# A decoder layer on eight cores: x, w_in, ada_w and the gate and up weights laid out by partition on the host

**Profiler page.** How to read it: one execution, slowest core, us unless ns; L and a number is a source line. 1 busy time by engine, 2 the same in 40 slices (tenths; PEclk the granted TensorE clock), 3 DMA queues, 4 the chain that set the end, 5 groups by cost and what they waited for, 6 DMA issues and landing times.

```text
span 845.2 us, 12938 instructions; the slowest of 8 cores (838.9 to 845.2 us)
## 1 busy us (share of the span) xinstructions
PE 776.4 (92%) x4278; PEld 395.6 (47%) x4360; DVE 445.7 (53%) x746; ACT 222.2 (26%) x391; POOL 323.0 (38%) x333
## 2 busy tenths in 40 slices
PE   0378998999999999999999999999999999999994
PEld 0344454555544545544554444444444444444672
DVE  0037445677588775557468853322113431278867
ACT  1021255345443455622531100011110001112320
POOL 4002223774565473312245500123230026546754
PEclk9679999999999999999999999999999999999998
DMA  8999996943201391258879930136362019875213
GB/s 169 175 156 207 161 235 116 203 92 76 70 26 54 122 132 68 72 92 109 105 95 153 152 51 0 57 69 100 51 100 25 1 28 153 104 90 110 92 76 124
DMA packets 108959, 85.98 MB, mean 102 GB/s; under 512 B 79712, under 2 KB 95328, under 8 KB 108896
## 3 DMA queue, kind: packets, MB, share of 16 engines
q0 software_dynamic: 94640, 39.33, 40.3%
q1 hardware_dynamic: 14256, 45.83, 16.9%
HBM read 116.08 MB, written 8.39 MB: 147 GB/s over the span
## 4 chain that ended last, share of the span: by engine, by line
PE 85%; DMA 5%; DVE 3%; issue 3%; POOL 2%; another core or an unknown queue 1%; ACT 0%; DVEq 0%; POOLq 0%; ACTq 0%
PE ps L644 35%; PE ps L671 18%; PE ps L386 9%; PE ps L395 8%; DMA arena<-w_in 5%; PE ps L464 5%; PE ps L403 3%; PE ps L471 2%; PE ps L378 1%; PE ps L504 1%; PE ps L530 1%; DVE arena L954 0%; PE ps L570 0%; PE ps L536 0%
## 5 line engine op out<-in xcount | busy, mean ns | idle before, releaser
L644 PE MATMUL ps<-arena 128*128 128x512 bf16 (+1 forms) x1492 | 307.3, 363 | 1.5
L644 PEld LDWEIGHTS ps<-arena 128*128 128x128 bf16 x1520 | 148.6, 98 | 155.6 <-issue 0.3
L671 PE MATMUL ps<-arena 128*128 128x512 bf16 x685 | 153.1, 379 | 2.5 <-DVE arena L1079 1.5
L1079 DVE TENSOR_TENSOR arena<-ps,arena 128x512 bf16<-128x512 f32 (+1 forms) x95 | 61.7, 651 | 163.8 <-PE ps L644 149.1
L830 ACT ACTIVATE arena<-ps 128x512 f32<-128x512 f32 (+1 forms) x95 | 53.3, 564 | 307.8 <-PE ps L644 307.8
L671 PEld LDWEIGHTS ps<-arena 128*128 128x128 bf16 x704 | 68.8, 98 | 83.3 <-issue 1.8
L386 PE MATMUL ps<-arena 128*128 128x512 bf16 x374 | 88.3, 383 | 6.2 <-DMA arena<-w_in 3.7
L1294 POOL TENSOR_TENSOR arena<-arena 128x1024 bf16<-128x1024 f32 x22 | 52.1, 2369 | 99.4 <-PE ps L671 99.2
L1229 POOL DMA_DIRECT2D arena<-w_gate x37 | 34.5, 933 | 141.6 <-PE ps L644 136.1
L395 PE MATMUL ps<-arena 128*128 128x512 bf16 x368 | 85.1, 379 | 0.9
L1125 DVE TENSOR_TENSOR arena<-ps,arena 128x512 f32<-128x512 f32 x64 | 43.5, 689 | 36.8 <-PE ps L671 36.7
(11 more groups left out here) (89 smaller groups left out, 804.4 us busy)
## 6 DMA issues: line engine op xcount, KB each, us to landing
arena<-x SPq DMA_DIRECT2D x32, 512.0 KB, 6.3
arena<-w_down SPq DMA_DIRECT2D x22, 512.0 KB, 4.2
arena<-w_gate POOLq DMA_DIRECT2D x37, 256.0 KB, 4.5
arena<-w_up POOLq DMA_DIRECT2D x37, 256.0 KB, 5.2
arena<-ada_w POOLq DMA_DIRECT2D x8, 1024.0 KB, 11.7
arena<-w_in POOLq DMA_DIRECT2D x7, 1024.0 KB, 67.8
out<-arena SPq DMA_DIRECT2D x14, 512.0 KB, 2.7
arena<-ada_w POOLq DMA_DIRECT2D x2, 2048.0 KB, 33.2
```

The lines of the kernel that those rows point to most:

```text
L644: ins = e.matmul(ps[pb + gu][:, 0:ncol], lhsT=wgu[w][:, gu, kc, :], rhs=h2T[b][:, kc, cs], start=(kc == 0), stop=(kc == 7))
L671: ins = e.matmul(ps[pb + half], lhsT=aT[:, tb, fi, t * 128:(t + 1) * 128], rhs=wd_s[:, fi, half * 512:(half + 1) * 512], start=(fi == 0), ...
L1079: e.tensor_tensor(out=aT[:, b, fi, cs], in0=ps[2 * (k % 2) + 1][:, 0:ncol], in1=sgate[k % 4][:, 0:ncol], op=ALU.mult).then_inc(s["dve_a"], 1)
```

**Timings so far.**

| what | us |
|---|---|
| median of 3 runs (lowest, highest) | 840.73 (840.55, 841.18) |
| the profiled execution's own time | 846.71 |
| its span on the slowest core (other cores) | 845.2 (838.9 to 840.5) |
| TensorE matmuls busy | 776.4 (92%) |
| VectorE / ScalarE / GpSimd busy | 445.7 / 222.2 / 323.0 |

**Computes.**

```python
mod = silu(c) @ ada_w + ada_b                  # 6 vectors of 1024
shift_m, scale_m, gate_m, shift_f, scale_f, gate_f = split(mod, 6)
h = x * (1.0 + scale_m) + shift_m
z = h @ w_in                                   # 1024 x 3584: conv c, x, b; q, k, v, gate
y_conv = b * short_conv(c * x_in)              # 3 taps along the sequence
y_ret = silu(g) * head_norm(retention(rotary(q), rotary(k), v))
x = layernorm(ALPHA * x + gate_m * (concat(y_conv, y_ret) @ w_out))
h = x * (1.0 + scale_f) + shift_f
x = layernorm(ALPHA * x + gate_f * ((silu(h @ w_gate) * (h @ w_up)) @ w_down))
```

**Change tried.** On the host, x is also given transposed (`x_l`: block, partition, eighth of the width, token), and ada_w, w_in and the pair w_gate, w_up are given so that what one partition receives lies in one piece. The loads take these; each x block is one transfer, each gate and up pair one transfer. The transposes of x on TensorE are gone, and hT is written from SBUF. Shift and scale for block 0 are loaded and formed in four pieces of 512 columns, the first w_in block in two halves, and its projection runs over the first half of the contraction for all four column groups, then the second. The load of x block 1 waits for w_in block 1 where it waited for block 2. Six small constants are one transfer; the float32 identity is loaded later. The projections of the convolution for blocks 8 to 11 stand at other places among the fillers. The diff, cut to its core:

```diff
-ADA_FIRST = [1, 0]
+ADA_FIRST = [2, 3, 0, 1]
...
-        F[n] = [[c[0]] + x(2, 4 * n - 8, 4 * n - 7), x(2, 4 * n - 7, 4 * n - 5), [c[1]] + x(2, 4 * n - 5, 4 * n - 4), ada(n - 1) + [c[2]]]
-    for n in (4, 5, 6, 7):
-        c = conv(4 + n)
-        F[n] = [[c[0]], [], [c[1]] + ada(n - 1), [c[2]]]
-    F[7][3] += x(3, 0, 2)
-    F[8] = [x(3, 2, 4), x(3, 4, 6), x(3, 6, 8) + ada(7), [("c1", 12)]]
+        F[n] = [[c[0]] + x(2, 4 * n - 8, 4 * n - 7), ada(n - 1) + x(2, 4 * n - 7, 4 * n - 5), [c[1]] + x(2, 4 * n - 5, 4 * n - 4), [c[2]]]
+    c = conv(8) + conv(9) + conv(10) + conv(11)
+    F[4] = [[c[0]], [], [c[1]] + ada(3), []]
+    F[5] = [[c[2]], [], [c[3]] + ada(4), [c[4]]]
+    F[6] = [[c[5]], [], [c[6]] + ada(5), []]
+    F[7] = [[c[7]], [], [c[8]] + ada(6), [c[9]]]
+    F[8] = [[c[10]] + x(3, 0, 2), x(3, 2, 4), [c[11]] + ada(7), [("c1", 12)]]
+    F[8][2] = [c[11]] + x(3, 4, 8) + ada(7)
...
-    adaw_d = din("ada_w", [D, 6 * D])
+    adaw_d = din("ada_w_l", [128, 12, 8, 512])
+    xT_d = din("x_l", [NB, 128, 8, 512])
-    win_d = din("w_in", [D, NIN])
+    win_d = din("w_in_l", [128, 7, 8, 512])
-    wg_d = din("w_gate", [D, DFF])
-    wu_d = din("w_up", [D, DFF])
+    wgu_d = din("w_gu_l", [NFC, 128, 2, 8, 128])
...
@@ TensorE @@
-            def x_group(dc, bk):
-                for t in range(4):
-                    ins = e.transpose(ps[bk][:, t * 128:(t + 1) * 128], xblk[:, t, dc * 128:(dc + 1) * 128], identf)
-                ins.then_inc(s["pe_x"], 1)
...
-            e.wait_ge(d_win[0], 16)
-            for cc in range(4):
-                proj_conv(0, cc, cc).then_inc(s["pe_c1"], 1)
+            for half in range(2):
+                e.wait_ge((d_win[0], s["d_win0b"])[half], 16)
+                e.wait_ge(s["act_h"], 2 * half + 2)
+                e.wait_ge(s["dve_h"], 2 * half + 2)
+                for cc in range(4):
+                    for kc in range(4 * half, 4 * half + 4):
+                        ins = e.matmul(ps[cc], lhsT=win[:, 0, kc, cc * 128:(cc + 1) * 128], rhs=hT[0][:, kc, :],
+                                       start=(kc == 0), stop=(kc == 7))
+                    if half == 1:
+                        ins.then_inc(s["pe_c1"], 1)
...
@@ ScalarE @@
-                e.wait_ge(s["pe_x"], g + 1)
-                e.activation(out=hT[tb % 2][:, dc, :], in_=ps[bk], func=AF.Identity,
+                e.wait_ge(d_x[tb // 2], 16 * (tb % 2 + 1))
+                if tb >= 2 and dc == 0:
+                    e.wait_ge(s["pe_vg"], 8 * (tb - 1))
+                e.activation(out=hT[tb % 2][:, dc, :], in_=xblk[:, dc, :], func=AF.Identity,
                              bias=modT[:, dc:dc + 1], scale=modT[:, 8 + dc:9 + dc]).then_inc(s["act_h"], 1)
...
@@ GpSimd @@
-            for i, blk in enumerate(ADA_FIRST):
-                e.dma_start(out=adab[i], in_=adaw_v[:, :, blk * 1024:(blk + 1) * 1024]).then_inc(d_ada[2 + i], 16)
-            for j in range(7):
-                e.dma_start(out=win[:, j, :, :], in_=win_v[:, :, j * 512:(j + 1) * 512]).then_inc(d_win[j], 16)
+            for i in range(2):
+                ada_load(adab[i], d_ada[2 + i], ADA_FIRST[i])
+            for i in range(2, 4):
+                ada_load(adab[i], d_ada[2 + i], ADA_FIRST[i])
+            e.dma_start(out=win[:, 0, 0:4, :], in_=win_d[:, 0, 0:4, :]).then_inc(d_win[0], 16)
+            e.dma_start(out=win[:, 0, 4:8, :], in_=win_d[:, 0, 4:8, :]).then_inc(s["d_win0b"], 16)
+            for j in range(1, 7):
+                win_load(j)
...
-                e.dma_start(out=wgu[w][:, 0, :, :], in_=wg_v[:, :, fc * 128:(fc + 1) * 128]).then_inc(d_wgu[w], 16)
-                e.dma_start(out=wgu[w][:, 1, :, :], in_=wu_v[:, :, fc * 128:(fc + 1) * 128]).then_inc(d_wgu[w], 16)
+                e.dma_start(out=wgu[w], in_=wgu_d[fc, :, :, :, :]).then_inc(d_wgu[w], 16)
...
@@ SyncE @@
-                for t in range(4):
-                    n = tb * 4 + t
-                    e.dma_start(out=xblk[:, t, :], in_=x_d[n * 128:(n + 1) * 128, :]).then_inc(s["d_x"], 16)
+                e.dma_start(out=xblk, in_=xT_d[tb, :, :, :]).then_inc(d_x[tb // 2], 16)
...
-            e.wait_ge(s["pe_x"], 8)
-            e.wait_ge(d_win[2], 16)
+            e.wait_ge(s["act_h"], 4)
+            e.wait_ge(s["dve_h"], 4)
+            e.wait_ge(d_win[1], 16)
             x_load(1)
```

More of the change, by code:

```diff
@@ L96, in filler_banks @@
 def filler_banks(items):
-    B = {("x", 16 + dc): dc % 4 for dc in range(8)}
-    B.update({("x", 24 + dc): dc for dc in range(4)})
-    B["c1", 4] = 0
+    B = {("c1", 4): 0}
     B.update({("h2", g): (2, 3, 2, 3, 0, 1, 2, 3)[g] for g in range(8)})
@@ L188, in build @@
     c_d = din("c_l", [128, 8])
-    adaw_d = din("ada_w", [D, 6 * D])
-    adabT_d = din("ada_bT", [128, 48])
+    adaw_d = din("ada_w_l", [128, 12, 8, 512])
+    xT_d = din("x_l", [NB, 128, 8, 512])
+    cst_d = din("consts", [128, 216])
     adabg_d = din("ada_bg", [2, D])
-    win_d = din("w_in", [D, NIN])
-    convw_d = din("convw_l", [128, 12])
+    win_d = din("w_in_l", [128, 7, 8, 512])
     wout_d = din("w_out", [D, D])
@@ L196, in build @@
     ln1b_d = din("ln1_b", [1, D])
-    ln1gT_d = din("ln1_gT", [128, 8])
-    ln1bT_d = din("ln1_bT", [128, 8])
-    wg_d = din("w_gate", [D, DFF])
-    wu_d = din("w_up", [D, DFF])
+    wgu_d = din("w_gu_l", [NFC, 128, 2, 8, 128])
     wd_d = din("w_down", [DFF, D])
@@ L205, in build @@
     identb_d = din("ident_b", [128, 128], BF16)
-    maskT_d = din("maskT", [128, 128])
-    dec_d = din("dec", [128, 12])
     rope_d = din("rope", [NB, 128, 768])
     out_d = nc.dram_tensor("out", [S, D], F32, kind="ExternalOutput").ap()
[L211 to L214, removed]
     A = Arena(nc, 207 * 1024)
@@ L223, in build @@
     identb = A.alloc([128], BF16)
[L224 to L227, removed]
+    cst = A.alloc([216], F32)
+    maskT = cst[:, 0:128]
+    gL4, vdec, eps4 = cst[:, 128:132], cst[:, 132:136], cst[:, 136:140]
+    convw = cst[:, 140:152].rearrange("p (a b) -> p a b", a=4)
+    abT = cst[:, 152:200]
+    lnT = cst[:, 200:216]
     halo = A.alloc([4, 2], F32)
@@ L235, in build @@
     eps1 = A.alloc([1], F32)
-    abT = A.alloc([48], F32)
     modT = A.alloc([32], F32)
-    lnT = A.alloc([16], F32)
     mod2 = A.alloc([16], F32)
@@ L258, in build @@
     X0 = A.off
-    xblk = A.alloc([4, D], F32)
+    xblk = A.alloc([8, 512], F32)
     H0 = A.off
@@ L295, in build @@
     wgu += [A.alloc([2, 8, 128], BF16, at=X0 + 4096 * i) for i in range(3)]
-    adab = [A.alloc([8, 1024], BF16, at=at) for at in (Y0 + 8192, Y0 - 16384)]
+    adab = [A.alloc([8, 512], BF16, at=at) for at in (Y0 + 8192, Y0 + 16384, Y0 - 16384, Y0 - 8192)]
     adal = [A.alloc([8, 512], BF16, at=at) for at in (G0, Y0 - 8192)]
@@ L310, in build @@
     names = (
-        "d_c d_abT d_idf d_idb d_lnT d_gate0 d_gate1 d_mask d_x d_rope0 d_rope1 d_wst d_ln "
[1 row of a table added]
         "d_xt0 d_xt1 d_wgu0 d_wgu1 d_wgu2 d_wgu3 d_wgu4 d_wgu5 d_wgu6 d_out0 d_out1 d_out2 d_out3 d_wd0 d_wd1 "
-        "d_ada0 d_ada1 d_ada2 d_ada3 d_win0 d_win1 d_win2 d_win3 d_win4 d_win5 d_win6 "
-        "pe_ada pe_x pe_qk pe_vg pe_c1 pe_c2 pe_c3 pe_trqk pe_S pe_r pe_T pe_try pe_out pe_h2 pe_gu pe_dn "
[1 row of a table added]
+        "pe_ada pe_qk pe_vg pe_c1 pe_c2 pe_c3 pe_trqk pe_S pe_r pe_T pe_try pe_out pe_h2 pe_gu pe_dn "
         "act_sc act_h act_v act_sg act_yT act_cs act_qkT act_u16 act_rn act_x1 act_h2 act_si act_x2 "
@@ L326, in build @@
         s = {k: st.enter_context(nc.semaphore(k)) for k in names}
-        d_ada = [s["d_ada%d" % i] for i in range(4)]
+        d_ada = [s["d_ada%d" % i] for i in range(6)]
+        d_x = [s["d_x0"], s["d_x1"]]
         d_win = [s["d_win%d" % i] for i in range(7)]
@@ L336, in build @@
         FILL = fillers()
-        ITEMS = [it for n in range(NIT) for place in FILL[n] for it in place]
+        ITEMS = [it for n in range(NIT) for place in FILL[n] for it in place if it[0] != "x"]
         BANK = filler_banks(ITEMS)
@@ L360, in wcount @@
         def wcount(li):
-            return 32 * (li // NW + 1 if li < len(LOADS) - 3 else 1)
+            return 16 * (li // NW + 1 if li < len(LOADS) - 3 else 1)
         def pair(p):
@@ L405, in proj_first @@
                 return ins
[L408 to L411, removed]
             e.wait_ge(s["act_sc"], 1)
-            for i, blk in enumerate(ADA_FIRST):
+            for i in range(4):
                 e.wait_ge(d_ada[2 + i], 16)
[L415 to L420, removed]
-            e.wait_ge(d_win[0], 16)
-            for cc in range(4):
-                proj_conv(0, cc, cc).then_inc(s["pe_c1"], 1)
+                mod_columns(adab[i], (4, 4, 5, 6)[i], (0, 4, 0, 0)[i])
+            for half in range(2):
[8 more added lines that the diff above has]
+                        ins.then_inc(s["pe_c1"], 1)
             e.wait_ge(d_win[1], 16)
@@ L434, in _ @@
                 proj_first(t, 0, 4 + t).then_inc(s["pe_qk"], 1)
[L436 to L442, removed]
             def left(it):
```

(110 more changed lines are left out.)

**After the run.** Run time went down by 0.56%.

The median of 4 runs is 836.17 us (835.89 to 836.67) against 840.94 us: 4.8 us less, ratio 0.9944 (95% interval 0.9927 to 0.9962). In the profiled executions the spans of the eight cores had a median of 839.7 us before and 833.4 us after. The profiled execution of the kernel before was itself a long one: in its other executions the eight spans have a median near 838.1 us, so differences read from the traces together come out up to 1.6 us larger than the difference of the times. Core 0 of before, the core of its page, lies 5.5 us above the median: it alone waited 2.6 us for an ada_w block near 130 us and lost clock there. What follows is therefore read on core 3, which has no such wait in either (spans of 838.9 and 833.5 us); where the cores differ much, the text says so.

What follows compares the result with a forecast made beforehand. The start was taken as bound by weight transfers, and TensorE as nearly always busy afterwards. Terms summed as 11 + 3 + 4.5 - 1.5 = 17 us, so 840.7 - 17 = about 823 us, range 811 to 831.

Steps and rivals of the forecast that it cites:

- some 10 us forecast for the start: Start of the kernel: 3.66 us of x transposes, 3 us less w_in and 4.5 us from rows, less what comes in.
- The transposes of the second x block stood on the path, 3.66 us go: TensorE after the wait before 74.12 us: one of three x blocks' transposes on the path, 3.66 us each, 11 us together.
- Half a block of w_in less ahead of the first projection, 3 us: First projection starts on half a w_in block, 0.5 MB less ahead of it: about 3 us gained.
- a tenth from longer rows, 4.5 us: Casting queue at the start estimated a tenth faster with longer rows: about 4.5 us of the 46.
- The two side sums of the forecast: Kernel time if the longer rows bring nothing, 830 us; if they bring a quarter, 813 us.
- The earlier start of the second x load gives back a microsecond or two: It takes engine time from the third and fourth w_in blocks; a microsecond or two lost at the wait before 74.12 us.
- The transposes of blocks 2 and 3 go, 7.3 us: Part of the 11 us for x transposes of three blocks on TensorE's path, 3.66 us each.
- Longer rows for gate and up bring nothing in the feed-forward part: Gate and up weights land in longer rows, but no feed-forward projection waits for them: no gain there.
- What the long rows were worth: Longer rows forecast to speed the casting queue by a tenth at the start, about 4.5 us; nothing for gate and up.

**Why the prediction was right in its direction and wrong in its size.**

Forecast were 823 us and 17 us gained; measured were 836.2 and 4.8. The direction held. The main cause of the measured outcome: of some 10 us forecast for the start only 0.7 arrived where the retention chunks begin (median of the cores, 103.4 to 102.7 us), for the larger part because the work that followed the shed transposes kept its place in VectorE's queue. With that work given to ScalarE the kernel took 830.85 us, 5.3 less. The chunks gave 6.1 us. These two figures come from the traces, where the median span of the cores fell by 6.3 us and not by 4.8; in which stretch the difference lies is not known.

- **The transposes of the second x block stood on the path, 3.66 us go.** This is the step that failed. They did go, but they were not the only thing that the next matmul waited for: their first half had run beside VectorE's rotations of q, and VectorE writes its half of hT (x scaled and shifted) for that block only behind those rotations, before and after. TensorE now waited 3.59 us for that half, which was whole at 82.9 us on core 3, only 1.2 us earlier than before, and on seven of the eight cores came out of the wait at a low clock. With all of that half given to ScalarE, which idled for 12.9 us there, the kernel took the 830.85 us named above. The forecast counted TensorE's busy time as path time and did not ask who else had to be done before the next matmul.
- **Half a block of w_in less ahead of the first projection, 3 us, and a tenth from longer rows, 4.5 us.** Nearly right in sum where it was meant: the first projection began 5.9 us earlier (medians of the cores, 48.4 to 42.5 us), and from 4 to 50 us the casting queue wrote 6.25 instead of 5.75 MB, 9% more. With the weights in short rows again it began 2.2 us later, so the rows gave about 2 us there and the rest of the change the larger part. But only 2.9 us of the lead was left at the fourth w_in block (72.8 to 69.8 us), since TensorE caught up with the loads again. The two side sums of the forecast do not come out as printed: without the 4.5 us for the rows 17 us become 12.5 and the time 828 us, not 830; a quarter of the 46 us would be 11.5 and give 816, not 813.
- **The earlier start of the second x load gives back a microsecond or two.** Right in mechanism, sized too small: with that load put back behind the third w_in block the kernel took 833.40 us, 2.8 less, and the fourth block was used at 65.75 instead of 69.84 us.
- **Left out: the clock.** On core 3, after the waits of 3.92 us for the fourth w_in block and 3.59 us for VectorE, the granted clock read 0.57 and 0.62 over the next 4 us, mostly the 1.2 GHz level, and each time TensorE needed 1.7 us more (8.75 for 7.07, 6.16 for 4.48). Before, after a wait of 1.06 us for that block, it stayed at 1.00. It does not follow every such wait: on core 1 it stayed at 1.00 after 3.47 us for the fourth block. The Trainium skill, "TensorE: Matmul & The Clock Gate", section "What's actually happening", says that the slow clock is the resting state and that activity releases it; the trace of core 3 agrees.
- **The transposes of blocks 2 and 3 go, 7.3 us.** With equal transposes put back at the changed kernel's places for them the kernel took 841.24 us, 5.1 more: 5.2 of 7.0 us counted on core 3, and those of chunk 3, 1.75 us, were swallowed, in the main by a wait for ScalarE (1.19 us, 0.31 with them). The rest of the 6.1 us gained in the chunks is in large part chunk 14, 16.47 to 15.39 us: GpSimd issues three gate and up loads there in 1.7 us instead of six in 5.4, and the wait of 0.9 us for its sum of q and k is gone. With six loads again this chunk took 16.2 us.
- **Longer rows for gate and up bring nothing in the feed-forward part.** Right: from the first gate and up projection to the end core 3 took 504.0 us before and 504.1 after.
- **What the long rows were worth** was underrated. With the weights in short rows and x by partition the kernel took 847.07 us, 10.9 more than the changed kernel: 3 us at the start, 0.8 in chunk 14, and on four cores 5 to 7 us in chunk 4, where an ada_w load in 1 KB packets fell behind the new x load in 16 KB packets. All of the change without the weight rows is thus slower than the kernel before, 847.07 against 840.62 us.

Open: even with ScalarE writing all of hT for the second x block, TensorE waits 3.5 us for the fourth w_in block. Whether a later x load and that order together give more was not tried, so whether the 5.3 and the 2.8 us add up is not known.

**What to carry to other kernels.**

Work taken off a busy engine shortens the span only as far as every other input of its next instruction is ready earlier too: before counting it, look up when the other engines finish what that instruction reads, and where that work stands in their queues. When one of two loads that share the DMA engines gets longer rows, look whether the other still lands in time: here the one left with short rows fell behind on half of the cores. A lead won at the first load is worth what is left of it at the last load that the same stage waits for.

**What the runs showed of the hardware.**

- Rows four to eight times as long (4 and 8 KB as written instead of 1 and 2 KB) raised the rate of the casting loads at the start little: 5.75 to 6.25 MB from 4 to 50 us at 84% of the engines, which is 9.2 to 10.1 GB/s per busy engine, with 5,076 and 1,477 packets over all queues. There the number of packets was not the main thing that held the engines.
- Between a load in 1 KB and one in 16 KB packets the engines shared by packets and not by bytes: in 5 us they moved 92 and 86 of them, 0.09 and 1.41 MB. The 1 MB load in short packets took 20.2 us from issue to landing on that core; in 8 KB packets, mostly done before the other load moved, it took 10.0 us.
- What a wait costs TensorE can be more than the wait: behind 3.59 us of waiting 20 matmuls took 6.16 instead of 4.48 us on seven of eight cores, 1.7 us more, at a granted clock of 0.62 (core 3); on the eighth they took 4.48.
